# Second half of a gated block's value projection as seven block products, with four statistics between them

**Profile.** How to read it: one execution, slowest core, us unless ns; L and a number is a source line. 1 busy time by engine, 2 the same in 40 slices (tenths; PEclk the granted TensorE clock), 3 DMA queues, 4 the chain that set the end, 5 groups by cost and what they waited for, 6 DMA issues and landing times.

```text
span 1308.1 us, 17925 instructions
## 1 busy us (share of the span) xinstructions
PE 1290.3 (99%) x6454; PEld 1081.5 (83%) x6454; DVE 787.4 (60%) x1253; ACT 660.3 (50%) x1202; POOL 349.2 (27%) x397
## 2 busy tenths in 40 slices
PE   7999999999999999999999999999999999999998
PEld 6997778788888888887888888889888888888886
DVE  5646888735698235897444653335457236578843
ACT  5379888624664326997244523414244234355632
POOL 2238877400010008773000000000000000668620
PEclk9999999999999999999999999999999999999999
DMA  5332100132192232001323323331332321421111
GB/s 195 85 106 65 45 25 14 49 104 96 58 257 80 98 97 81 1 0 33 113 97 97 97 86 99 97 96 59 99 98 95 123 97 49 130 65 49 33 65 65
DMA packets 72500, 107.81 MB, mean 82 GB/s; under 512 B 3572, under 2 KB 31464, under 8 KB 72296
## 3 DMA queue, kind: packets, MB, share of 16 engines
q1 hardware_dynamic: 70128, 100.49, 24.4%
q0 software_dynamic: 2176, 6.27, 1.9%
q10 hardware_dynamic: 120, 0.05, 0.0%
HBM read 104.70 MB, written 2.10 MB: 82 GB/s over the span
## 4 chain that ended last, share of the span: by engine, by line
PE 91%; DVE 4%; issue 2%; ACT 1%; DMA 1%; SPq 0%; DVEq 0%; POOL 0%; ACTq 0%; POOLq 0%
PE ps L574 24%; PE ps L576 24%; PE ps L575 24%; PE ps L777 3%; PE ps L1121 2%; PE ps L973 2%; PE ps L790 1%; PE ps L963 1%; PE ps L1065 1%; PE ps L756 1%; PE ps L964 1%; PE ps L804 1%; DVE sp L2334 1%; PE ps L805 1%; DMA x_tok<-in_x 1%
## 5 line engine op out<-in xcount | busy, mean ns | idle before, releaser
L1857 DVE TENSOR_TENSOR w_lo<-stage,w_hi 128x1024 fp32r<-128x1024 f32 (+4 forms) x180 | 214.3, 1191 | 374.7 <-ACT w_hi L1233 374.5
L1233 ACT ACTIVATE w_hi<-stage 128x1024 fp32r<-128x1024 f32 (+4 forms) x180 | 182.7, 1015 | 417.8 <-PE ps L576 412.5
L574 PE MATMUL ps<-a0h,w_hi 128*128 128x512 f32 x512 | 204.6, 400 | 0.8 <-DVE q_lo L2521 0.8
L576 PE MATMUL ps<-a0h,w_lo 128*128 128x512 f32 x512 | 199.9, 390 | 0.0
L575 PE MATMUL ps<-a0l,w_hi 128*128 128x512 f32 x512 | 199.5, 390 | 0.0
L2623 POOL TENSOR_TENSOR small<-small 128x16 f32<-128x16 f32 (+2 forms) x14 | 32.3, 2313 | 387.9 <-DVE small L1941 284.4
L576 PEld LDWEIGHTS ps<-a0h,w_lo 128*128 128x128 f32 x512 | 96.1, 188 | 20.6
L574 PEld LDWEIGHTS ps<-a0h,w_hi 128*128 128x128 f32 x512 | 96.2, 188 | 20.1 <-issue 1.3
L575 PEld LDWEIGHTS ps<-a0l,w_hi 128*128 128x128 f32 x512 | 96.3, 188 | 18.3 <-issue 0.2
L574 PE MATMUL ps<-w_hi,a0h 128*128 128x512 f32 (+1 forms) x280 | 106.3, 380 | 0.1
L576 PE MATMUL ps<-w_hi,a0l 128*128 128x512 f32 (+1 forms) x280 | 104.3, 373 | 0.0
(11 more groups left out here) (347 smaller groups left out, 2969.5 us busy)
## 6 DMA issues: line engine op xcount, KB each, us to landing
stage<-in_a_w_in SPq DMA_DIRECT2D x48, 512.0 KB, 3.7
stage<-in_ple_w_gate SPq DMA_DIRECT2D x16, 512.0 KB, 3.3
stage<-in_sb_w_in SPq DMA_DIRECT2D x16, 512.0 KB, 3.7
stage<-in_a_w_out SPq DMA_DIRECT2D x16, 512.0 KB, 3.3
stage<-in_b_w_in SPq DMA_DIRECT2D x16, 512.0 KB, 3.7
stage<-in_w_kv_shared SPq DMA_DIRECT2D x14, 512.0 KB, 4.3
stage<-in_mla_w_in SPq DMA_DIRECT2D x8, 512.0 KB, 3.9
stage<-in_sb_w_out SPq DMA_DIRECT2D x8, 512.0 KB, 3.3
```

Of the source, the lines that this page charges most:

```text
L574: pe.matmul(bank, wh, mh, start=start and not seeded, stop=False, skip_group_check=seeded)
L576: return pe.matmul(bank, wl, mh, start=False, stop=stop, skip_group_check=seeded)
L1233: act.activation(slab(w_hi[r % 2], L, nk, w), slab(stage[q], L, nk, w), ACT.Copy).then_inc(S("hi_ready"), 1)
L1857: dve.tensor_tensor(slab(w_lo[r % 2], L, nk, w), slab(stage[stage_of[r][0]], L, nk, w), slab(w_hi[r % 2], L, nk, w), ALU.subtract)\
```

**Old kernel.**

| what | value |
|---|---|
| median of 3 runs | 1309.9 us (1309.74 to 1310.02) |
| profiled execution | 1309.88 us |
| its span in the trace | 1308.1 us |
| TensorE (PE) busy | 1290.3 us, 99% of the span |
| VectorE (DVE) busy | 787.4 us, 60% |
| ScalarE (ACT) busy | 660.3 us, 50% |
| GpSimd (POOL) busy | 349.2 us, 27% |
| granted TensorE clock, mean | 0.999 of full speed |

**Computes.**

```python
def gmlp_mixer(h, w_in, ln_g, ln_b, ws, bs, w_out):      # h = rms_norm(x, a_norm_g)
    z = h @ w_in                                         # [512, 1024] @ [1024, 6144]
    u, v, g = jnp.split(z, 3, axis=-1)
    v = layer_norm(v, ln_g, ln_b)
    v = v.reshape(b, nc, CHUNK, A_GROUPS, A_GROUP_DIM)   # 4 chunks of 128 tokens, 16 groups of 128
    wsm = jnp.where(causal[None], ws, jnp.zeros_like(ws)).astype(v.dtype)
    sv = jnp.einsum('gts,bcsgd->bctgd', wsm, v) + bs.T[:, :, None].astype(v.dtype)
    y = u * sv.reshape(b, s, A_WIDTH) * jax.nn.silu(g)
    return y @ w_out
```

**Change tried.** The value projection becomes two layers: `g_v` keeps its first 1024 columns as two ordinary groups, and `g_w` computes the last 1024 as seven products of blocks of 512 inputs by 512 columns by 256 tokens, on sums of blocks of the input and of the weights. The code of `sh_v` is made general for it (semaphore counts, tiles and output shape become parameters). The input sums are made by ScalarE and VectorE during `g_v`; two weight sums are made by DMAs that accumulate, issued by GpSimd, and VectorE makes the others between the products. Four of the eight bn_stats of this half are placed between the products and four at the start of `g_u`. The row sums of the spatial weights, with all that belongs to them, move from the second group of `g_v` to the first of `g_u`; their bank condition moves with them.

```diff
-    def __init__(self, extra, sums):
-        self.extra, self.sums = extra, sums
+    def __init__(self, nth, norm, extra, total, sums, out, shape):
+        self.nth, self.norm, self.extra, self.total, self.sums, self.out, self.shape = nth, norm, extra, total, sums, out, shape
         self.home, self.landed = {}, {}
+
+    def count(self, name, n):
+
+        return n + self.nth * {"sums_in": 64, "adds_in": 64, "s_hi": 8, "s_ok": 8, "s_lo": 4, "first_out": 6, "sums_out": 12}[name]
...
+    g_f = put("g_f", [P, 4, 4, T // 2], 48)
+    g_lo = put("g_lo", [P, 4, 4, T // 2], 48, F32R)
...
-        Linear("sh_v", w_sh, 8, columns(D, 2 * D), True, A0, items("h_kv"), fast=Fast(sv_slots, (s_hi, s_lo))),
+        Linear("sh_v", w_sh, 8, columns(D, 2 * D), True, A0, items("h_kv"), 
+               fast=Fast(0, 2, sv_slots, s_f, (s_hi, s_lo), lambda m, half: v_sh[:, m, half * T:half * T + T], lambda bank: bank[:, :])),
...
-        Linear("g_v", w_g, 8, columns(GW, 2 * GW), True, A0, items("h_g")),
+        Linear("g_v", w_g, 8, columns(GW, GW + D), True, A0, items("h_g")),
+        Linear("g_w", w_g, 8, columns(GW + D, 2 * GW), True, A0, items("h_g"),
+               fast=Fast(1, 3, sv_slots, g_f, (s_hi, g_lo), lambda m, half: v_g[:, 8 + 4 * half:12 + 4 * half, m, :],
+                         lambda bank: bank[:, :].rearrange("p (g d) -> p g d", g=4))),
...
-               "sh_v": ("sums_out", 4),
-               "gate1": ("g_read", 0), "g_v": ("g_read", 8), "g_u": ("g_read", 24), "g_g": ("g_read", 40)}
+               "sh_v": ("sums_out", 4), "g_w": ("sums_out", 16),
+               "gate1": ("g_read", 0), "g_v": ("g_read", 8), "g_u": ("g_read", 16), "g_g": ("g_read", 32)}
...
-            if G == lin["g_v"].group0 + 2:
+            if G == lin["g_u"].group0 + 1:
                 pe.wait_ge(S("ws_bias"), 4)
...
+            pe.wait_ge(S("first_out"), L.fast.count("first_out", 6))
+
         fast(lin["sh_v"])
-        pe.wait_ge(S("first_out"), 6)
...
         def ws_sums():
 
-            G = lin["g_v"].group0
+            G = lin["g_u"].group0 + 1
             pe.wait_ge(S("ws_ok"), 4)
-            pe.wait_ge(S(group_read[G][0]), group_read[G][1])
+            pe.wait_ge(S(group_read[G - 2][0]), group_read[G - 2][1])
...
-        linear("g_v", 2, second={6: ws_sums})
-        linear("g_u")
+        linear("g_v", 2)
+        fast(lin["g_w"])
+        linear("g_u", before={6: ws_sums})
...
-        linear("g_v", v_read, [nothing, nothing] + [ws_hi(q) for q in range(4)] + [nothing] * 10)
-        linear("g_u", extra=[nothing, nothing] + [v_normed(m) for m in range(MB)], near=True)
+        gw = lin["g_w"]
+        linear("g_v", v_read, [nothing, nothing, gained(gw, (0, 1), "h_g"), gained(gw, (2, 3), "h_g"), nothing, nothing,
+                               sums_hi(gw, (0, 1)), sums_hi(gw, (2, 3))])
+        fast_tokens(gw)
+        linear("g_u", extra=[lambda: [ws_hi(q)() for q in range(4)], nothing, nothing, nothing] + [v_normed(m) for m in range(MB)], near=True)
...
+                if stats and j == 21:
+                    dve.wait_ge(S("sums_out"), count("sums_out", 8))
+                    stats(range(2, 4), (3,))
+                if stats and j == 25:
+                    dve.wait_ge(S("first_out"), count("first_out", 6))
+                    stats(range(2), (2,))
...
+        def fast_stats(ms, gs):
+
+            for n in ms:
+                for g in gs:
+                    dve.bn_stats(bn_st[:, n, g, :], v_g[:, 4 * g:4 * g + 4, n, :]).then_inc(S("bn_done"), 1)
+
+        def last_stats():
+
+            dve.wait_ge(S("sums_out"), gw.fast.count("sums_out", 12))
+            fast_stats(range(2), (3,))
+            fast_stats(range(2, 4), (2,))
...
-        linear("g_v", v_stats, [nothing, nothing, norm(2, 1e-5, "g_v")] + [ws_low(q) for q in range(4)] + [ws_bias])
+        gw = lin["g_w"]
+        linear("g_v", v_stats, [nothing, nothing, norm(2, 1e-5, "g_v"), sums(gw, (0,)), sums(gw, (1, 2, 3)), nothing,
+                                sums_lo(gw, (0, 1)), sums_lo(gw, (2, 3))], between=True)
+        fast_tokens(gw, fast_stats)
...
-        linear("g_u", normed_to(ug, 2), [v_moments, v_shift], near=True)
+        linear("g_u", normed_to(ug, 2), [last_stats, lambda: [ws_low(q)() for q in range(4)], v_moments, v_shift, ws_bias], near=True)
...
         root(nrm, MB, "nrm_in", 3, "nrm_ok")
+        weight_sums(lin["g_w"])
         root(bn_rs, MB, "bn_in", 1, "bn_ok")
```

More of the change, by code:

```diff
@@ L437, in build @@
                     if name in ("t", "b12"):
-                        to, landed, need = L.fast.extra[p + 2 * (name == "t")], (S("adds_in"), 64), None
+                        to, landed, need = L.fast.extra[p + 2 * (name == "t")], (S("adds_in"), L.fast.count("adds_in", 64)), None
                     else:
@@ L534, in load_sums @@
         def load_sums(L):
-            sp_.wait_ge(S("rstd_done"), 2)
+            sp_.wait_ge(S("rstd_done"), L.fast.norm)
             for name, p, to, src, landed, need in L.fast.order:
@@ L554, in _ @@
                     load(r)
-                    if r == lin["sh_k"].load0 + 5:
-                        load_sums(lin["sh_v"])
+                    for ahead, L2 in (("sh_k", "sh_v"), ("g_v", "g_w")):
+                        if r == lin[ahead].load0 + 5:
+                            load_sums(lin[L2])
                     if r == 3:
@@ L913, in fast @@
                     pe.wait_ge(S(group_read[G - 1][0]), group_read[G - 1][1] - 2)
-                    pe.wait_ge(S("s_lo"), 1)
+                    pe.wait_ge(S("s_lo"), L.fast.count("s_lo", 1))
                 if n == 2:
-                    pe.wait_ge(S("s_lo"), 4)
+                    pe.wait_ge(S("s_lo"), L.fast.count("s_lo", 4))
                 if n == 3:
@@ L919, in fast @@
                 if n == 4:
-                    pe.wait_ge(S("first_out"), 4)
+                    pe.wait_ge(S("first_out"), L.fast.count("first_out", 4))
                 if n == 5:
-                    pe.wait_ge(S("sums_out"), 8)
+                    pe.wait_ge(S("sums_out"), L.fast.count("sums_out", 8))
                 for k in range(4):
@@ L1061, in _ @@
                 if s >= 4:
-                    pe.wait_ge(S("g_read"), 36 + (s - 4) + 1)
+                    pe.wait_ge(S("g_read"), lin["g_g"].read0 - 4 + (s - 4) + 1)
                 pe.wait_ge(S("sv_read"), g + 1)
@@ L1222, in split @@
                 if name in ("t2", "t4"):
-                    act.wait_ge(S("s_ok"), {"t2": 5, "t4": 7}[name] + p)
+                    act.wait_ge(S("s_ok"), L.fast.count("s_ok", {"t2": 5, "t4": 7}[name] + p))
                 else:
@@ L1560, in hi_two, with sums_hi, gained @@
             return do
-        def sums_hi(qs):
+        def sums_hi(L, qs):
             def do():
                 for q in qs:
-                    act.wait_ge(S("s_ok"), q + 1)
-                    act.activation(s_hi[:, q, :, :], s_f[:, q, :, :], ACT.Copy).then_inc(S("s_hi"), 1)
+                    act.wait_ge(S("s_ok"), L.fast.count("s_ok", q + 1))
+                    act.activation(L.fast.sums[0][:, q, :, :], L.fast.total[:, q, :, :], ACT.Copy).then_inc(S("s_hi"), 1)
             return do
-        def gained(sets, name):
+        def gained(L, sets, name):
             def do():
@@ L1573, in do, with fast_tokens, evict @@
                     for k in range(4):
-                        last = act.activation(s_f[:, q, k, :], xT[:, k0 + k, t0:t0 + T // 2], ACT.Identity, scale=gain(name, k0 + k))
+                        last = act.activation(L.fast.total[:, q, k, :], xT[:, k0 + k, t0:t0 + T // 2], ACT.Identity, scale=gain(name, k0 + k))
                     last.then_inc(S("s_hi"), 1)
             return do
-        def fast_tokens(L, t):
-            def evict(to, bank, m, sem):
-                act.activation(to, bank, ACT.Identity, scale=nrm[:, m:m + 1]).then_inc(S(sem), 1)
+        def fast_tokens(L):
+            out = L.fast.out
+            def evict(to, bank, m):
+                act.activation(to, L.fast.shape(bank), ACT.Identity, scale=nrm[:, m:m + 1]).then_inc(S("first_out"), 1)
             a = ps[4 * (L.group0 % 2):4 * (L.group0 % 2) + 2]
@@ L1588, in fast_tokens @@
                     act.wait_ge(S("ring_used"), L.load0 + 4)
-                    act.wait_ge(S("nrm_ok"), 2)
+                    act.wait_ge(S("nrm_ok"), L.fast.norm)
                     for m in range(2):
-                        evict(t[:, m, T:D], a[m][:, :], m, "first_out")
+                        evict(out(m, 1), a[m], m)
                     for m in range(2):
-                        evict(t[:, 2 + m, 0:T], a[m][:, :], 2 + m, "first_out")
+                        evict(out(2 + m, 0), a[m], 2 + m)
                 if j == 23:
@@ L1596, in fast_tokens @@
                     for m in range(2):
[L1597 to L1601, removed]
+                        evict(out(m, 0), a[m], m)
+        sv = lin["sh_v"]
```

(63 more changed lines are left out.)

**Estimate beforehand.** TensorE was taken to bound the kernel, without idle time in the value projection. Saved matmuls and added waits, -5.4 + 6.2 + 1.5 + 0.7, gave +3.0 us, or 1312.9 us, range 1311.0 to 1314.5.

**Effect.** Run time stayed within half a per cent, up by 0.38%.

The changed kernel takes 1315.31 us (median of 7 runs, 1314.24 to 1315.86), the kernel before beside it 1310.02 us (1309.74 to 1310.30): a ratio of 1.0038, 95% interval 1.0027 to 1.0049, so 5.3 us slower. The seven runs lie in two clusters, three at 1314.24 to 1314.41 us with a mean granted clock of 0.997 and four at 1315.31 to 1315.86 with 0.996. The profiled execution is one of the first three, 1314.41 us, with a span of 1312.6 us against 1308.1.

A forecast was written before the change was run, and what follows sets the result against it.

The forecast's parts named there:

- three waits of TensorE: Before g_u's second group 6.2 us, at the third half slab 1.5, at the fifth about 0.7.
- 24 matmuls fewer: In the changed half of the value projection: 168 matmuls instead of 192, 24 x 0.226 = -5.4 us.
- Weight sums, input sums and four statistics hidden beside the products: In the block products: sums hidden as in the shared value projection, four early statistics fit too; no time added.
- The stop before g_u's second group: TensorE stands still 6.2 us for VectorE's ws_b multiplications, behind the second weight split and two evictions of ug.
- Waits at the third and fifth half slab: At the block products' start: 1.5 us behind four ScalarE evictions and a split, then about 0.7 behind two statistics.
- the second term: At the block products: two statistics put the fifth half slab about 0.7 us behind.
- The sum: Whole kernel: -5.4 + 6.2 + 1.5 + 0.7 = +3.0 us, or 1312.9 us.
- No later slack: After these waits: TensorE has no later slack that would take up the +3.0 us.

**Why the prediction was wrong.**

The forecast was 1312.9 us, 3.0 us slower, within 1311.0 to 1314.5: the 24 matmuls saved were to be outweighed by three waits of TensorE. The time is 1315.31. The direction and the place were right; the sum lacked a term, the half clock behind the longest wait, some 2.4 us.

**The main cause of the outcome** is the place of the bias of the spatial weights in VectorE's order. Its four multiplications must be over before g_u's second group may write its banks, and they stand behind a weight split that is released only when the first group ends. TensorE stops for 6.2 us (831.04 to 837.25), and the next matmuls then run at half clock, for 1.8 us more in the trace. With these multiplications put one load earlier in VectorE's list, and nothing else changed, the kernel takes 1306.47 us, against 1310.14 for the kernel before: 0.27% faster instead of 0.4% slower. With the move made alone, in the kernel before with its ordinary value projection, it takes 1318.03 us.

Step by step:

- **24 matmuls fewer, -5.4 us.** Right. The products take from 767.39 us to 807.14, 39.75 us, of which 168 matmuls at 0.227 us are 38.1 and waits 1.4, with small slow restarts behind them; 24 more at that distance would be 5.4.
- **Weight sums, input sums and four statistics hidden beside the products.** Right: apart from two half slabs (pieces of 128 rows by 512 columns of the weights) at the start TensorE does not wait in the products, with VectorE busy for 33.6 of 39.8 us.
- **The stop before g_u's second group, 6.2 us**, from 1.1 of waiting, 1.2 for the split, two evictions of 0.68 and 2.5 for the multiplications. Right: 6.2 us. The links came out at 1.3, 1.1, 1.2 for the evictions together and 2.5 us, each within 0.25 of its term.
- **Waits at the third and fifth half slab, 1.5 and 0.7 us.** Right in place, too large: 1.2 and 0.2 us in the trace. By its own rows the first would have been 1.3: four evictions of 0.68, the split of 0.63 and 0.69 make 4.0 us, not 4.2. No row showed the statistics behind the second term; in the trace after, two of them take 1.3 us together. With ScalarE splitting the third slab between the evictions as well, the time fell from 1306.47 to 1305.78 us.
- **The sum.** This step failed. It took the stop of TensorE for its length only, and put the price of the clock at nothing without a word on it. During the stop the granted clock fell from 1.00 to 0.50, and the first eight distances between matmuls behind it took 3.57 us instead of 1.81: 1.8 us in the profiled run, which is one of the three shorter ones of the changed kernel (1314.41 us); 2.3 us in the trace of the move alone. With 27 matmuls of zeros in the wait, as many as fill it, the kernel takes 1312.87 us, 2.4 us less than the changed one, and the clock stays at 1.00: with the price of the clock gone, the time is the one that was forecast. That it agrees to 0.03 us is partly luck: the two waits at half slabs were 0.8 us too large, and 0.4 us of slow restarts were left out.
- **No later slack.** Right: the 4.6 us at the end of g_u are still 4.5 at the end of the span.

The terms of the trace, -5.4 + 6.2 + 1.8 + 1.2 + 0.2, make 4.0 of the 4.5 us between the two spans. Most of the rest is in the traces too: four distances of 0.31 to 0.34 us instead of 0.227, two behind the waits in the products and two at the start of g_u, are 0.4 us, and 0.1 lies ahead of g_v. The runs of the changed kernel spread over 1.6 us, those with TensorE kept busy over 0.65: the spread goes with the half clock, and probably shows how long it lasts. The mean granted clock of each run fits this, 0.997 in the three runs up to 1314.41 us and 0.996 in the four from 1315.31 on. There is no trace of one of these four, so this is argued and not shown.

The Trainium skill describes the mechanism on its page "TensorE: Matmul & The Clock Gate", in "Part 1: The HAM clock gate (the "warmup" mystery)": the slow clock of 1.2 GHz is the default of an idle engine, activity brings back 2.4 GHz, and how many matmuls run slowly at a kernel's start differs from run to run of one kernel. The traces here agree with the first two: the clock is 0.50 in the stop and behind it, and 1.00 again once the matmuls have run. On the third, which no run here shows at a kernel's start, eight slow distances in one trace and eleven in another are of two kernels; of one kernel there are only the two clusters of runs, which fit it.

**What to carry to other kernels.**

When work moves with its bank condition, look at what its engine has in front of it in program order at the new place: an item behind a split that waits for a group's end can't be over before that end, however idle the engine is (VectorE was idle for 6.03 us just before). A stop of a TensorE that is busy all the time is to be priced as its length and, where the granted clock falls in it, some 2 us more (1.8 and 2.3 here). The gain of fewer matmuls (here 3.7 us with the bias in place, 4.4 with the slab too) is soon lost to a single such stop.

**What the runs showed of the hardware.**

A single stop of 6.2 us costs more than 6.2 us of work: the granted clock fell to 0.50 inside the stop, stayed there when the work began again, and came back only after eight slow distances in one trace and eleven in another (1.8 and 2.3 us). 27 matmuls of zeros in the wait, whose result nobody needs, held the clock up and brought back 2.4 us (1315.31 to 1312.87 us). The stop of 1.2 us at the third half slab left the granted clock at 1.00.
